# Norms in a one-core transformer kernel: squares by halves, turning by a diagonal of inverse roots, waits by token and by feature tile

## What was changed

Six edits. (1) For the norms of cross attention, of the feed-forward part and the last one, ScalarE squares 512 columns at a time: the first half's sum, divided by D and with eps added by an extra `Identity` on one column, is the bias of the root that closes the second half. (2) The projections of `mix()` and `cross()` signal token tile 0 on its own (`proj_mm`), and each add of 512 columns raises `x_ready`. (3) In those two norms VectorE no longer scales 1,024 columns into `XN`; it makes a 128x128 diagonal of the inverse roots, and TensorE multiplies `X` by it instead of by the identity, token 0 first, then token 1. (4) `hT` is signalled tile by tile, and TensorE waits for each tile in the first pass over it; this also in the norms of the experts, of attention and of `mix()`. (5) In the last norm the adds, the scaling and the stores go by halves, and the adds of both tokens stand ahead of the first scaling. (6) The `keep_busy` multiplications around the transpositions change in number and place; the output projection of cross attention puts its second half into banks 0 and 1.

```diff
@@ -664,9 +666,11 @@
                 k = min(4, FC - 4 * j)
                 rows(FFN_DOWN0 + j, a["f_w_down_2"][0][4 * j * P:(4 * j + k) * P, :], k, D)
             for t in range(TT):
-                sp.wait_ge(s["x_ready"], 7 * TT + 2 * t + 2)
-                sp.dma_start(out.rearrange("b (t p) d -> t p (b d)", p=P)[t], X[:, t, :]).then_inc(s["out_stored"], 16)
-            sp.wait_ge(s["out_stored"], 16 * TT)
+                for half in range(2):
+                    cols = slice(half * 512, (half + 1) * 512)
+                    sp.wait_ge(s["x_ready"], 11 * TT + 2 * t + half + 1)
+                    sp.dma_start(out.rearrange("b (t p) d -> t p (b d)", p=P)[t][:, cols], X[:, t, cols]).then_inc(s["out_stored"], 16)
+            sp.wait_ge(s["out_stored"], 16 * 2 * TT)
...
@@ -690,10 +694,27 @@
                             mm = pe.transpose(PS[:, bank + j, at:at + P], v[:, t, c * P:(c + 1) * P], ident)
                     mm.then_inc(s["norm_turned"], 1)
 
+            def turn_scaled(name, bank):
+
+                m = SCALED.index(name)
+                for t in range(TT):
+                    pe.wait_ge(s["norm_xn"], TT * m + t + 1)
+                    for c in range(KD):
+                        at = (c % 2) * T + t * P
+                        mm = pe.matmul(PS[:, 4 + c // 2, at:at + P], X[:, t, c * P:(c + 1) * P], rdiag[:, t, :],
+                                       start=True, stop=True, skip_group_check=True)
+                        if t and c % 2:
+                            mm.then_inc(s["norm_turned"], 1)
+                    if t == 0:
+                        keep_busy(bank, 6)
+
+            def hT_step(name, k):
+
+                pe.wait_ge(s["norm_hT_dve"] if k < KD // 2 else s["norm_hT_act"], KD // 2 * TURNED.index(name) + k % (KD // 2) + 1)
...
             def hT_wait(name):
-                m = TURNED.index(name)
-                pe.wait_ge(s["norm_hT_dve"], m + 1)
-                pe.wait_ge(s["norm_hT_act"], m + 1)
+                hT_step(name, KD // 2 - 1)
+                hT_step(name, KD - 1)
...
                     if g % 2:
-                        mm.then_inc(s["pool_mm"], 1)
+                        mm.then_inc(s["proj_mm"], 1)
...
-                hT_wait(name)
...
                 pe.wait_ge(s["row_loaded"], 64 * (q + 1))
                 for t in range(TT):
                     o = PS[:, 4, t * 64:t * 64 + GROUPS + EXPERTS]
                     for k in range(KD):
+                        if t == 0 and (k == 0 or k >= KD // 2):
+                            hT_step(name, max(k, KD // 2 - 1))
                         mm = pe.matmul(o, hT[:, k, t * P:(t + 1) * P], rw[:, k, :], start=(k == 0), stop=(k == KD - 1))
                 mm.then_inc(s["logits"], 1)
...
-                hT_wait("attn")
                 slab_wait(MLA0)
                 w = slab(MLA0)[:, 0:KD * (KV_RANK + ROPE)].rearrange("p (k n) -> p k n", k=KD)
                 for t in range(TT):
                     for k in range(KD):
+                        if t == 0:
+                            hT_step("attn", k)
                         mm = pe.matmul(PS[:, t, 0:KV_RANK + ROPE], hT[:, k, t * P:(t + 1) * P], w[:, k, :], start=(k == 0), stop=(k == KD - 1))
...
                     for f in (2 * b, 2 * b + 1):
                         for k in range(kx):
+                            if i == 0 and f == 0:
+                                hT_step("mix", k)
                             mm = pe.matmul(PS[:, b, f % 2 * T:(f % 2 + 1) * T], w[:, k, f * P:(f + 1) * P], x[:, k, :], start=(k == 0), stop=(k == kx - 1))
                     mm.then_inc(s["fm_mm"] if b == 0 else s["slabs_done"], 1)
...
-            def token_slab(n, x, bank, i=0, kx=KD):
+            def token_slab(n, x, bank, i=0, kx=KD, first_token=None):
...
@@ -1129,6 +1154,8 @@
                         pe.wait_ge(s[f"evac{t}"], i)
                     for k in range(kx):
                         mm = pe.matmul(PS[:, bank + t, :], x[:, k, t * P:(t + 1) * P], w[:, k, :], start=(k == 0), stop=(k == kx - 1))
+                    if t == 0 and first_token is not None:
+                        mm.then_inc(first_token, 1)
                 mm.then_inc(s["slabs_done"], 1)
...
                 turn_norm("mix")
-                hT_wait("mix")
                 pe.wait_ge(s["ct_act"], 1)
...
                             if half == 0 and t == 0 and k % 2 == 0:
                                 pe.wait_ge(s["merged"], k // 2 + 1)
                             mm = pe.matmul(PS[:, 2 * half + t, :], hT[:, k, t * P:(t + 1) * P], w[:, k, :], start=(k == 0), stop=(k == KD - 1))
-                    mm.then_inc(s["slabs_done"], 1)
+                        mm.then_inc(s["slabs_done"] if t else s["proj_mm"], 1)
...
@@ -1301,13 +1327,12 @@
                     w = slab(n).rearrange("p (k n) -> p k n", k=KD)
                     for f in range(4):
                         for k in range(KD):
+                            if half == 0 and f == 0:
+                                hT_step("cross", k)
                             mm = pe.matmul(PS[:, 2 * half + f // 2, f % 2 * T:(f % 2 + 1) * T], w[:, k, f * P:(f + 1) * P], x[:, k, :], start=(k == 0), stop=(k == KD - 1))
                     mm.then_inc(s["slabs_done"], 1)
 
-                keep_busy(7, 16)
-                turn_norm("cross")
-                keep_busy(3, 3)
-                hT_wait("cross")
+                turn_scaled("cross", 0)
...
                 for half in range(2):
-                    token_slab(CROSS0 + 2 + half, oxT, 2 + 2 * half)
+                    token_slab(CROSS0 + 2 + half, oxT, 2 - 2 * half, first_token=s["proj_mm"])
 
             def ffn():
-                keep_busy(7, 16)
-                turn_norm("ffn")
-                keep_busy(3, 3)
-                hT_wait("ffn")
...
@@ -1352,6 +1374,8 @@
                     for h in range(2):
                         for f in range(2):
                             for k in range(KD):
+                                if j == 0 and h == 0 and f == 0:
+                                    hT_step("ffn", k)
                                 mm = pe.matmul(PS[:, 2 * (j % 2) + h, f * T:(f + 1) * T], w[:, k, h, f * P:(f + 1) * P], hT[:, k, :], start=(k == 0), stop=(k == KD - 1))
...
@@ -1422,7 +1446,35 @@
                         for gain, dst in zip(gains, dsts):
                             last = act.activation(dst[:, c, :], PS[:, bank + j, (c % 2) * T:(c % 2 + 1) * T], ACT.Copy,
                                                   scale=vec(gain, at + c))
-                last.then_inc(s["norm_hT_act"], 1)
+                        last.then_inc(s["norm_hT_act"], 1)
+
+            def norm_halves(name, base, by_token=False):
+
+                n = NORMS.index(name)
+                act.activation(stat[0:1, 112 + n:113 + n], eps[0:1, :], ACT.Sqrt)
+
+                def added(t, half):
+                    act.wait_ge(s["x_ready"], base + (2 * t + half if by_token else 2 * half + t) + 1)
+
+                def first_half(t):
+                    added(t, 0)
+                    step(act.activation(XN[:, t, 0:512], X[:, t, 0:512], ACT.Square, accum_out=ssh[:, t:t + 1]))
+                    step(act.activation(ssb[:, t:t + 1], ssh[:, t:t + 1], ACT.Identity, bias=eps, scale=1.0 / D))
+
+                def second_half(t):
+                    added(t, 1)
+                    act.activation(XN[:, t, 512:], X[:, t, 512:], ACT.Square, accum_out=ssq[:, t:t + 1]).then_inc(s["norm_ssq"], 1)
+                    act.wait_ge(s["norm_ssq"], TT * n + t + 1)
+                    act.activation(rms[:, t:t + 1], ssq[:, t:t + 1], ACT.Sqrt, bias=ssb[:, t:t + 1], scale=1.0 / D).then_inc(s["norm_rms"], 1)
+
+                if by_token:
+                    for t in range(TT):
+                        first_half(t)
+                        second_half(t)
+                else:
+                    for half in (first_half, second_half):
+                        for t in range(TT):
+                            half(t)
...
             def cross():
-                norm("cross", ready=6 * TT)
+                norm_halves("cross", 5 * TT)
                 hT_upper("cross", ["x_norm_g_2"])
...
             def ffn():
-                norm("ffn", ready=7 * TT)
+                norm_halves("ffn", 7 * TT)
...
                     act.activation(cacc[j % 2][:, 0:2, :], cacc[j % 2][:, 0:2, :], ACT.Gelu_apprx_tanh).then_inc(s["ffn_gelu"], 1)
-                norm("out", ready=8 * TT, each=2)
+                norm_halves("out", 9 * TT, by_token=True)
...
@@ -1779,7 +1831,16 @@
                         for gain, dst in zip(gains, dsts):
                             last = dve.tensor_scalar(dst[:, c, :], PS[:, bank + j, (c % 2) * T:(c % 2 + 1) * T],
                                                      vec(gain, at + c), None, ALU.mult)
-                last.then_inc(s["norm_hT_dve"], 1)
+                        last.then_inc(s["norm_hT_dve"], 1)
+
+            def norm_diag(name):
+
```

(53 more changed lines are left out.)

## What the kernel has to compute

```python
def _rmsnorm(x, g):
    xf = x.astype(jnp.float32)
    y = xf * lax.rsqrt(jnp.mean(xf * xf, axis=-1, keepdims=True) + EPS)
    return (y * g.astype(jnp.float32)).astype(x.dtype)

def second_block(x, mem, ...):
        h = _rmsnorm(x, mix_norm_g[l])
        proj = h @ w_in[l]
        ...
        x = x + merged @ w_out[l]
        h = _rmsnorm(x, x_norm_g[l])
        x = x + _cross_attn(h, _rmsnorm(mem, mem_norm_g[l]), x_wq[l], x_wkv[l], x_wo[l])
        h = _rmsnorm(x, f_norm_g[l])
        x = x + _conv_ffn(h, f_w_up[l], f_conv_w[l], f_conv_b[l], f_w_down[l])
    return _rmsnorm(x, final_norm_g)
```

## Baseline

| what | value |
|---|---|
| time, median of 3 runs | 1742.47 us (1740.42 to 1742.9) |
| the profiled execution | 1745.04 us, its span 1743.2 us |
| mean granted TensorE clock | 0.989 of full speed |
| PE busy | 1630.2 us, 94% |
| DVE / ACT busy | 451.9 us, 26% / 232.0 us, 13% |
| mean HBM traffic | 291 GB/s; 425 to 427 in the experts' slices, 24 to 184 in the slices from cross attention on |
| ACT square of 128x1024 (L1412), x18 | mean 1050 ns |
| matmuls of the up projection (L1355), x704 | 152.2 us of the chain that ended last |

### One profiled run, no edit

One profiled execution on the slowest core, in us unless ns is written; L12 is line 12 of the kernel. 1 busy time (PEld: TensorE's weight loads), 2 busy tenths in 40 slices (PEclk: granted clock), 3 DMA queues, 4 the chain that ended last, 5 costly groups with the idle time before them and its releaser, 6 DMA issues.

```text
span 1743.2 us, 22328 instructions
## 1 busy us (share of the span) xinstructions
PE 1630.2 (94%) x9157; PEld 1014.8 (58%) x9157; DVE 451.9 (26%) x967; ACT 232.0 (13%) x503; POOL 97.5 (6%) x165
## 2 busy tenths in 40 slices
PE   7999988888899999999988888889999998999998
PEld 7755444444446657655444444448577777688843
DVE  4211111111113324221111111134976211244411
ACT  4110100000002121111000000021123012100000
POOL 2200000000000000193000000010000000000000
PEclk9999999999999999999999999998999999999999
DMA  9999999999997342899999999995233541444400
GB/s 334 350 378 426 427 427 425 426 425 426 426 413 279 136 169 98 318 417 425 427 425 426 427 427 427 425 376 204 102 140 111 184 134 60 131 163 153 145 24 24
DMA packets 106755, 508.21 MB, mean 292 GB/s; under 512 B 16874, under 2 KB 46155, under 8 KB 73675
## 3 DMA queue, kind: packets, MB, share of 16 engines
q1 hardware_dynamic: 104411, 502.05, 71.9%
q10 hardware_dynamic: 2288, 5.40, 0.8%
HBM read 504.28 MB, written 3.15 MB: 291 GB/s over the span
## 4 chain that ended last, share of the span: by engine, by line
PE 39%; DMA 16%; DVE 3%; ACT 1%; issue 1%; DVEq 0%; ACTq 0%
DMA ring<-in_w_up 16%; PE PS L1355 9%; PE PS L863 6%; PE PS L1120 5%; PE PS L1365 4%; PE PS L1131 2%; PE PS L906 2%; PE PS L1294 2%; PE PS L1304 2%; PE PS L1283 2%; PE PS L892 1%; ACT XN L1412 1%; PE PS L808 0%; DVE arena L2122 0%; PE PS L1332 0%
## 5 line engine op out<-in xcount | busy, mean ns | idle before, releaser
L863 PE MATMUL PS<-ring,arena 128*64 128x256 f32 x4032 | 461.0, 383 | 69.3 <-DMA ring<-in_w_up 51.5
L863 PEld LDWEIGHTS PS<-ring,arena 128*64 128x64 f32 x4032 | 290.9, 137 | 260.5 <-DMA ring<-in_w_up 71.1
L906 PE MATMUL PS<-ring,arena 128*64 128x512 f32 x1024 | 233.8, 598 | 1.2 <-ACT arena L1504 1.2
L1940 DVE TENSOR_TENSOR arena<-PS,arena 128x256 f32<-128x256 f32 x64 | 27.2, 425 | 737.8 <-ACT arena L1496 737.8
L906 PEld LDWEIGHTS PS<-ring,arena 128*64 128x64 f32 x1024 | 68.2, 136 | 157.9 <-issue 157.9
L1355 PE MATMUL PS<-hT,ring 128*128 128x256 f32 x704 | 152.2, 379 | 0.6 <-issue 0.6
L1355 PEld LDWEIGHTS PS<-hT,ring 128*128 128x128 f32 x704 | 133.7, 190 | 18.9 <-issue 0.8
L892 PE MATMUL PS<-arena,hT 64*128 64x512 f32 x512 | 127.2, 615 | 1.9 <-ACT arena L1513 1.9
L1120 PE MATMUL PS<-hT,ring 128*128 128x256 f32 x448 | 101.1, 387 | 1.0 <-issue 1.0
L1120 PEld LDWEIGHTS PS<-hT,ring 128*128 128x128 f32 x448 | 86.6, 195 | 14.8 <-issue 2.8
L1504 ACT ACTIVATE arena<-PS 128x256 f32<-128x256 f32 x64 | 24.6, 384 | 519.3 <-PE PS L879 519.3
(11 more groups left out here) (387 smaller groups left out, 1390.7 us busy)
## 6 DMA issues: line engine op xcount, KB each, us to landing
ring<-in_w_up SPq DMA_DIRECT2D x64, 2048.0 KB, 25.6
ring<-in_w_down SPq DMA_DIRECT2D x64, 2048.0 KB, 24.6
ring<-in_w_gate SPq DMA_DIRECT2D x62, 2048.0 KB, 25.5
ring<-in_f_w_up SPq DMA_DIRECT2D x22, 1024.0 KB, 6.6
ring<-in_w_in SPq DMA_DIRECT2D x9, 2048.0 KB, 13.2
ring<-in_f_w_down SPq DMA_DIRECT2D x5, 2048.0 KB, 7.9
arena<-in_w_gate SPq DMA_DIRECT2D x2, 2048.0 KB, 22.4
ring<-in_x_wkv SPq DMA_DIRECT2D x2, 2048.0 KB, 8.0
```

What stands on the lines that cost most here:

```text
L863: mm = pe.matmul(PS[half * WINDOW:(half + 1) * WINDOW, bank, m * half_f:(m + 1) * half_f], xw[bank][:, k, :], mat[:, k, half * half_f:(hal ...
L906: mm = pe.matmul(PS[half * WINDOW:(half + 1) * WINDOW, 3, :], hidT[:, w, k * WINDOW:(k + 1) * WINDOW], mat[:, k, half * 512:(half + 1) * 5 ...
```

## On the chip

New time over old: 0.996, so close to no change.

The kernel after takes 1736.95 us (median of 20 runs, 1731.65 to 1743.09) against 1743.85 us before (20 runs, 1740.42 to 1748.57): ratio 0.996, 95% interval 0.995 to 0.997. That is 6.9 us, where 12.2 were forecast (1730.3 us, range 1726.0 to 1735.0). The forecast started from 1742.47 us, the median of three runs; over 20 runs the kernel before takes 1.4 us more, and this is part of the 6.65 us between forecast and result.

A forecast was written before the change was run, and what follows sets the result against it. The prediction took TensorE as the limit from the second block on, standing still during norms. Savings of 7.6 us (turned norms), 2.3 (last norm), about 1 each (attention, mix) and 0.3 (experts) sum to 12.2, giving 1730.3 us, between 1726.0 and 1735.0.

The forecast's parts named there:

- 3.8 us off each turned norm: Norms ahead of cross attention and feed-forward: first pass over hT ends near 5.8 us instead of 9.6; 7.6 us together.
- the eight turns of a token: In the two turned norms, token 1's eight turns on TensorE were taken at about 1 us.
- The path up to the turn: Turned norms, after the projection: add 0.70, half square about 0.6, root, inverse and diagonal about 0.9 us; token 0's diagonal waits behind the add.
- the step that token 1 can be turned after 2.3 us: Turned norms: token 1 ready some 2.3 us after the projection, TensorE there at about 2.9, after six constant multiplications.
- The first pass over hT: Start of the projection after each turned norm: ends near 5.8 us instead of 9.6, with eight matmuls of 0.22 us.
- The last norm: 2.3 us forecast: Kernel's end: token 1's add skips token 0's 1.28 us scaling, halves overlap; scaling about 2 us earlier, smaller store some tenths.
- Waits by tile elsewhere: Waits by tile alone save about 1 us each in attention and mix, 0.3 us among the experts.
- The rival: TensorE, with 16 fewer constants ahead of each norm, leaves the wait at its lower clock: 1758 us; chance of slower 0.02.

## Looking back

### Why the gain was 6.9 us and not 12.2

**The main cause of the measured gain.** TensorE waited for whole norms, and now it waits less. Most of it is the waiting by feature tile: with TensorE again waiting for all eight tiles of hT, and all else kept, the kernel took 1742.03 us, ratio to before 0.9992 (0.9977 to 1.0008), where the full change gives 0.996 (0.995 to 0.997). The traces put 1.5 us of it on each of the two turned norms and 0.95 to 1.2 us on the norm of mix. The last norm adds 1.1 us. By the profiles the full change saves 1.8 + 1.8 us in the turned norms, 1.1 in the last one, 0.15 in attention and 0.95 to 1.2 in mix (between executions whose clocks were alike there), 5.7 to 6.0 us in all. The medians say 6.9, and the interval of the ratio leaves room for 5.2 to 8.7 us.

**The step that failed: 3.8 us off each turned norm.** It came to 1.8 us. The prediction took about 1 us for the eight turns of a token, from sixteen transpositions in 1.97 us, and supposed a product with the diagonal to cost the same. It costs double: 2.05 and 1.79 us for eight, since a float32 product is two instructions and a transposition one. The six constant multiplications between the tokens were mis-sized in the same way, at about 0.7 us where they take 1.34 (12 instructions). So TensorE's work in the norm was 5.2 us and not the 2.7 forecast, and all of it is on the path. With X transposed instead (the scaling left out) the time from the projection to the next matmul fell from 6.34 to 4.49 us; with the diagonal, but without the constants between, it fell to 5.00 us. The Trainium skill, FP8 and Floating Point Precision, "TensorE Precision Notes", has true FP32 as four passes through the array. The trace agrees as far as it can show it: the down projection's product of 512 columns is two instructions of 0.43 us (75.55 us for 176), which is four times 512 columns at 2.4 GHz.

**The path up to the turn was right.** The forecast had the diagonal of token 0 behind the add, and its turn start 1.2 us after the projection; it was 1.16 us (1410.04 to 1411.20). So was the step that token 1 can be turned after 2.3 us and that TensorE gets there later: its diagonal was made 2.3 us after the projection (by 1412.35), and TensorE turned to it 2.2 us after that. But the early start did not pay for what it cost. With whole squares, scaling into XN and transpositions, but with the tokens signalled singly and the waits by tile, the turn started 3.57 us after the projection and took 1.75 us, so that the next matmul came after 5.31 us, 1.0 us less than in the full change; that kernel took 1733.51 us.

**The first pass over hT was counted at half its length.** The forecast had this pass, the eight products of the next projection that read the tiles of hT for the first time, end at 9.6 us before and 5.8 us after, with eight matmuls of 0.22 us. The 0.22 us, from 27.87 us for 128, are per instruction; eight products are 16 instructions, 3.5 us. Before, the pass so ended at about 11.3 us. With the forecast's own turn times TensorE would have started the pass at 3.9 us and ended it at about 7.4, an estimate from 3.9 + 3.5, and not at 5.8, where the last eviction was thought to set the end. The two slips nearly cancel: 3.9 us of gain in place of 3.8.

**The last norm: 2.3 us forecast, 1.1 us measured.** The forecast had the last scaling end about 2 us earlier and some tenths from the smaller last store; it was 0.6 and 0.5 us. Token 1's add was thought to wait for all of token 0's scaling, 1.28 us; it waited 0.84, as token 1's matmuls end 3.4 us after token 0's. The overlap of halves brought nothing: from the start of token 1's adds to the end of its root it is 2.84 us in halves (1733.96 to 1736.80) and was 2.73 whole (1735.59 to 1738.32). Ahead of the root, two half squares of 0.63 us, two reads of the sum of 0.19 and 0.29 for the bias stand against one square of 1.06 and one read of 0.19. The Trainium skill, VectorE: DVE Perf Modes, "The TRN2 errata", tells of a fixed extra cost that ScalarE and VectorE pay per instruction, and not in proportion to the elements, when they read from SBUF. The trace agrees that a part of the time is fixed: two squares of 512 columns take 1.26 us where one of 1,024 takes 1.06. With this norm put back alone the kernel took 1738.52 us, 1.6 us more than the full change.

**Waits by tile elsewhere: 1 us in attention, 1 us in mix, 0.3 us among the experts.** In attention it was 0.15 us: 3.6 us of multiplications for the memory's keys stand between the turn and the first use of hT, so there was hardly a wait to take away. For the experts the code has the memory's turn or keys in that place too, and nothing can be read off: from the first square of the norm ahead of them to the first square of the next norm the two stretches took 498.0 to 501.5 us and 494.9 to 498.2 us in the seven profiles, and the two kernels that wait for all of hT (500.5 and 497.5 us before, 498.0 and 496.7 us with the waits put back) are not the slow ones. In mix the step was right in size: 1.2 us between two kernels whose projection ran at full clock (15.05 us from the turn's end to the projection's end with the waits put back, 13.82 with the waits by tile), and 0.95 us between two in which the clock came back 4.3 and 4.1 us after the turn's start. The profile after shows only 0.1 us against the profile before, as its clock came back 5.8 us after the turn's start and the projection began at half speed.

**The rival did not come.** It had TensorE come out of the norm at the lower clock, at 1758 us. The projection behind the cross norm took 27.63 us against 27.87, and 27.63 also with the six constants between the tokens taken out. Nor does the clock account for the shortfall: the mean granted clock was 0.991 over the 20 runs after and 0.990 over 17 runs of the kernel before.

### What to carry to other kernels

Before a transposition is merged with a scaling as a product with a diagonal, count TensorE's instructions: in float32 it is twice a transposition here (16 instructions against 8, 2.05 and 1.79 us against 1.09 and 0.87 for eight tiles), and it pays only while TensorE has that time to spare in the stretch. A norm here is a chain over three engines. When such a chain is shortened on VectorE and ScalarE, add up the third engine's own work in the same stretch, constants included; it is the new floor. Waiting by tile in the first pass over an operand is a cheap edit, and is worth what the evictions still lack when the turn ends (about 1.2 us here), but hardly anything where other work already fills that time (0.15 us in attention).

### What the runs showed of the hardware

The granted clock falls to 0.50 for some microseconds in different places from one execution to the next, and the time follows it. The 20 runs after went from 1731.65 us at a mean clock of 0.995 to 1743.09 us at 0.986; a straight line through them has 1.25 us for 0.001 of mean clock and accounts for 93% of their variance (33% and 83% in the two sets of 17 runs of the kernel before). One such place is cross attention, whose code the change leaves alone there. In the profile before, the stretch of the first values product ran at full clock:

```profile
1460.00:1462.50 2.50, 2.50 (x24) 2.50 (x24) 0.32 (x3) 2.08 (x8) 0.00 (x0) 1.00 0.00 0
```

In the profile after it did not:

```profile
1457.50:1460.00 2.50, 2.19 (x10) 2.19 (x11) 0.61 (x2) 2.08 (x8) 0.00 (x0) 0.50 0.00 0
```

TensorE had been busy for 1.09 and 1.10 us of the two pieces of 2.5 us ahead of it there, and for 0.54 and 1.34 us of the two pieces ahead in the profile before, which kept its clock. The product (32 instructions) took 6.70 us after, 3.84 before and in the run with transpositions, and between 5.3 and 6.3 in the other four. Whether the change's earlier start makes the fall there more likely was not tested. Two single profiles that differ in such a place can hide a gain of 1 us in front of it, as in mix.
